# Expert results added to the residual on chip, with TensorE's work on the expert items pipelined

**Profiler page.** The page is one execution under the profiler, slowest core; times in us unless marked ns, Lnnn a source line. Parts: engine busy times, 40 slices in busy tenths (PEclk is TensorE's granted clock), DMA queues, the critical chain, the costliest instruction groups (busy, mean ns, idle before and its releaser), DMA issues.

```text
span 2312.2 us, 25726 instructions
## 1 busy us (share of the span) xinstructions
PE 1856.0 (80%) x8535; PEld 1123.3 (49%) x8535; DVE 858.8 (37%) x1021; ACT 413.3 (18%) x626; POOL 149.6 (6%) x231
## 2 busy tenths in 40 slices
PE   1379989989998999899768877777777877777781
PEld 1258768768786878678643322222222222222220
DVE  6976646645555455433541111111111111111115
ACT  2132332332213221522101000000000000000001
POOL 2000000000000000200000000000000000000000
PEclk8589999999998999899879999999899899989896
DMA  8945445536445444643439999999999999999976
GB/s 335 376 147 182 146 144 178 186 116 221 146 146 187 162 154 159 255 120 124 175 140 418 410 414 409 401 414 402 396 400 411 400 402 398 407 387 395 399 322 240
DMA packets 138711, 648.89 MB, mean 281 GB/s; under 512 B 15808, under 2 KB 15928, under 8 KB 83872
## 3 DMA queue, kind: packets, MB, share of 16 engines
q1 hardware_dynamic: 128384, 608.22, 68.3%
q0 software_dynamic: 10272, 39.97, 5.0%
HBM read 637.08 MB, written 29.92 MB: 288 GB/s over the span
## 4 chain that ended last, share of the span: by engine, by line
PE 48%; DMA 37%; DVE 9%; issue 3%; ACT 1%; POOL 1%; SPq 1%; DVEq 0%; ACTq 0%; POOLq 0%
DMA m_raw<-in_w 34%; PE psum L1372 11%; PE psum L1374 10%; PE psum L1373 10%; PE psum L1618 7%; PE psum L1637 2%; DVE ada_acc L962 2%; DMA ada_raw<-in_w_ada 1%; PE psum L1463 1%; PE psum L1403 1%; PE psum L1512 1%; PE psum L1500 1%; DVE h L1206 1%; PE psum L1384 1%; DMA head_rows<-in_ret_norm_w 1%
## 5 line engine op out<-in xcount | busy, mean ns | idle before, releaser
L1618 PE MATMUL psum<-m_raw,xT 128*64 128x512 f32 x1056 | 482.7, 605 | 111.8 <-DMA m_raw<-in_w 110.3
L1372 PE MATMUL psum<-w_hi,act_hi 128*128 128x512 f32 x1152 | 462.5, 401 | 35.2 <-DVE w_lo L1008 25.8
L1619 PE MATMUL psum<-m_raw,xT 128*64 128x512 f32 x1056 | 485.0, 607 | 0.0
L1374 PE MATMUL psum<-w_hi,act_lo 128*128 128x512 f32 x1152 | 452.2, 393 | 0.0
L1373 PE MATMUL psum<-w_lo,act_hi 128*128 128x512 f32 x1152 | 451.5, 392 | 0.0
L1637 PE MATMUL psum<-m_raw,aT 128*64 128x512 f32 x528 | 303.1, 739 | 115.4 <-DVE aT L1311 115.4
L1618 PEld LDWEIGHTS psum<-m_raw,xT 128*64 128x64 f32 x1056 | 140.2, 139 | 428.3 <-issue 428.0
L1638 PE MATMUL psum<-m_raw,aT 128*64 128x512 f32 x528 | 303.0, 739 | 0.0
L1008 DVE TENSOR_TENSOR w_lo<-w_raw,w_hi 128x1024 fp32r<-128x1024 f32 x144 | 176.2, 1223 | 270.0 <-ACT w_hi L752 267.0
L1372 PEld LDWEIGHTS psum<-w_hi,act_hi 128*128 128x128 f32 x1152 | 218.4, 190 | 85.9 <-issue 31.8
L1297 DVE COPY xT<-psum 128x512 f32<-128x512 f32 x34 | 23.5, 691 | 598.1 <-PE psum L1598 598.1
(11 more groups left out here) (264 smaller groups left out, 1307.6 us busy)
## 6 DMA issues: line engine op xcount, KB each, us to landing
m_raw<-in_w SPq DMA_DIRECT2D x396, 1024.0 KB, 25.2
ada_raw<-in_w_ada SPq DMA_DIRECT2D x128, 512.0 KB, 3.5
w_raw<-in_w_in SPq DMA_DIRECT2D x112, 512.0 KB, 4.6
ada_raw<-in_w_ada SPq DMA_DIRECT2D x32, 1024.0 KB, 7.6
w_raw<-in_w_out SPq DMA_DIRECT2D x32, 512.0 KB, 3.9
y_in<-y_dram SPq DMA_DIRECT2D x8, 1024.0 KB, 13.3
x_st<-in_x POOLq DMA_DIRECT2D x4, 1024.0 KB, 8.7
x<-in_x POOLq DMA_DIRECT2D x4, 1024.0 KB, 9.7
```

The lines of the kernel that those rows point to most:

```text
L1372: mm(psum[:, t, :], act_hi[:, k, tok], wh, start=k == 0, stop=False)
L1374: m = mm(psum[:, t, :], act_lo[:, k, tok], wh, start=False, stop=k == KT - 1)
L1618: mu = mm(psum[0:SLOTS, 4, :], xT[:, k, :], m_raw[c][:, cols], start=k == 0, stop=k == KT - 1)
L1619: mv = mm(psum[SLOTS:P, 4, :], xT[:, k, :], m_raw[c + 1][:, cols], start=k == 0, stop=k == KT - 1)
```

**Old kernel.**

| what | before |
|---|---|
| median of 3 runs | 2311.8 us (2310.12 to 2313.77) |
| the profiled execution's own time | 2313.83 us |
| its span | 2312.2 us |
| mean granted TensorE clock (of full) | 0.911 |
| TensorE busy in the span | 1856.0 us |
| VectorE / ScalarE busy | 858.8 / 413.3 us |
| share of the span of the weight queue (q1) on 16 DMA engines | 68.3% |
| share of the GpSimd queue (q0) | 5.0% |

**Reference program.**

```python
    x = x + g1 * mix
    h2 = rms_norm(x, norm2_w[l]) * (1.0 + sc2) + sh2
    y = hierarchical_moe(h2.reshape(B * S, D), w_coarse[l], b_coarse[l], w_fine[l], b_fine[l], w1[l], w3[l], w2[l])
    x = x + g2 * y.reshape(B, S, D).astype(x.dtype)
...
def expert_block(args):
    x_i, e = args
    return (jax.nn.silu(x_i @ w1[e]) * (x_i @ w3[e])) @ w2[e]
```

**Patch.** TensorE's products of an item are split: the first two pieces of the next item's w1 and w3 are multiplied before this item's w2, the other six after it, and the weights are loaded in that order. The scatter, the DRAM tensor of results and the final pass are gone. In their place VectorE multiplies the result in PSUM by a column of gates and by g2; ScalarE rounds it to fp32r and VectorE takes the remainder into the other 64 partitions, so that y_parts has 128 rows; VectorE compares a row of token numbers with the token of each slot (token_hot, 128x512); and TensorE multiplies this one-hot by y_parts in eight half tiles of two products each, in two alternating pairs of PSUM banks. VectorE adds each half tile to x1. Six of the eight stand between the next item's weight products, two after them. The table now holds tokens and gates for 128 partitions. Stores of x1 follow the last additions. ScalarE copies both halves of xT.

```diff
...
-            def load_item(i, e):
-                for c in range(ITEM_PIECES):
-                    hold(sp, m_used, ITEM_PIECES * (i - 1) + c + 1)
+            def load_body(i, e):
+                for c in range(HEAD_PIECES, UV_PIECES):
+                    hold(sp, body_used, (UV_PIECES - HEAD_PIECES) * (i - 1) + c - HEAD_PIECES + 1)
+                    load_piece(c, e)
...
+            def load_head(i, e):
+                for c in range(HEAD_PIECES):
+                    hold(sp, head_used, HEAD_PIECES * (i - 1) + c + 1)
+                    load_piece(c, e)
...
+            def load_w2(i, e):
+                for c in range(UV_PIECES, ITEM_PIECES):
+                    hold(sp, w2_used, FT * (i + 1) + c - UV_PIECES + 1)
                     load_piece(c, e)
...
-            with sp.Fori(1, NE) as i:
-                load_item(i, i)
+            load_head(1, 1)
+            load_body(1, 1)
+            with sp.Fori(2, NE) as i:
+                load_head(i, i)
+                load_w2(i - 1, i - 1)
+                load_body(i, i)
...
+            e_last = sp.value_load(late_e[0:1, bass.ds(items - NE, 1)], min_val=0, max_val=NE - 1)
+            for c in range(UV_PIECES, ITEM_PIECES):
+                hold(sp, w2_used, FT * items + c - UV_PIECES + 1)
+                load_piece(c, e_last)
+            last = sp.value_load(n_items[0:1, 1:2], min_val=NE - 1, max_val=MAX_ITEMS - 1)
+            for u in range(2 * TT):
+                t, _, cols = half_tile(u)
+                hold(sp, hot_taken, 2 * TT * last + 2 + u + 1)
+                sp.dma_start(out_rows[t][:, cols], x1[:, t, cols]).then_inc(fin_stored, 16)
             hold(sp, xg_in, 16 * items + 32)
-            sp.dma_start(g2_row[:, :], mod_flat[3 * D:4 * D].partition_broadcast(P)).then_inc(g2_in, 16)
-            hold(sp, m_used, ITEM_PIECES * items)
-            hold(sp, y_scattered, 16 * items)
-            y_rows = y_dram.rearrange("(t p k) d -> t p k d", p=P, k=2)
-            for u in range(2 * TT):
-                t, cols = half_tile(u)
-                sp.dma_start(y_in[:, t, :, cols], y_rows[t][:, :, cols]).then_inc(y_back[u], 16)
-            for u in range(2 * TT):
-                t, cols = half_tile(u)
-                sp.wait_ge(fin_ready, u + 1)
-                sp.dma_start(out_rows[t][:, cols], fin[:, t, cols]).then_inc(fin_stored, 16)
             sp.wait_ge(fin_stored, 32 * TT)
...
+            pool.dma_start(token_row[:, :], A["token_row"]).then_inc(add_row_in, 16)
+            for n in range(2):
+                pool.dma_start(g2_row[SLOTS * n:SLOTS * (n + 1), :],
+                               mod_flat[3 * D + D // 2 * n:3 * D + D // 2 * (n + 1)].partition_broadcast(SLOTS)).then_inc(add_row_in, 16)
...
-            def scatter():
-                pool.indirect_dma_start(out=y_dram, out_offset=bass.IndirectOffsetOnAxis(ap=idx_out[:, 0:1], axis=0),
-                                        in_=y_sb[:, :], in_offset=None,
-                                        bounds_check=2 * S - 1, oob_is_err=False).then_inc(y_scattered, 16)
...
+            with pool.Fori(0, items) as i:
                 hold(pool, xgT_done, i + 2)
                 hold(pool, xg_in, 16 * i + 32)
-                pool.tensor_copy(idx_in[:, :], table[:, 0, bass.ds(i + 2, 1)]).then_inc(idx_ready, 1)
-                hold(pool, idx_ready, 2 * i + 3)
+                pool.tensor_copy(idx_in[:, :], table[:, bass.ds(i + 2, 1)]).then_inc(idx_ready, 1)
+                hold(pool, idx_ready, i + 3)
                 gather()
-                hold(pool, y_scattered, 16 * i)
-                pool.sem_inc(y_free, 1)
-                pool.tensor_copy(idx_out[:, :], table[:, 1, bass.ds(i, 1)]).then_inc(idx_ready, 1)
-                hold(pool, idx_ready, 2 * i + 4)
-                hold(pool, y_ready, 2 * i + 4)
-                scatter()
...
-                act.wait_ge(m_used, ITEM_PIECES * i + ITEM_PIECES)
-                act.wait_ge(y_free, i + 1)
-                act.activation(y_sb[:, 0:D // 2].rearrange("p (b n) -> p b n", b=2), psum[0:SLOTS, 0:2, :], ACT.Copy).then_inc(y_ready, 1)
-            for u in range(2 * TT):
-                t, cols = half_tile(u)
-                act.wait_ge(y_back[u], 16)
-                act.activation(fin[:, t, cols], y_in[:, t, 0, cols], ACT.Copy, scale=gates[:, t, 0:1]).then_inc(y0_scaled, 1)
+                act.wait_ge(y_ready, i + 1)
+                for n in range(2):
+                    act.activation(y_parts[0:SLOTS, D // 2 * n:D // 2 * (n + 1)], y_gated[SLOTS * n:SLOTS * (n + 1), :], ACT.Copy).then_inc(y_rounded, 1)
...
-            chain(dve.tensor_tensor(slot_hot[:, :, :], iota_n, per[:, 3, :].unsqueeze(2).broadcast_to([P, 2 * TT, SLOTS]), ALU.is_equal))
+            chain(dve.tensor_tensor(slot_hot[:, :, :], rank_of[:, :].unsqueeze(1).broadcast_to([P, 2 * TT, P]),
+                                    per[:, 3, :].unsqueeze(2).broadcast_to([P, 2 * TT, P]), ALU.is_equal))
...
-            dve.tensor_scalar(table[:, :, :], psum[0:SLOTS, 6, 0:2 * TABLE].rearrange("s (c i) -> s c i", c=2), float(NOWHERE), None,
-                              ALU.add).then_inc(table_ready, 1)
+            chain(dve.tensor_scalar(slot_token[:, :], psum[:, 6, 0:TABLE], float(NOWHERE), None, ALU.add))
+            chain(dve.tensor_copy(slot_gate[:, :], psum[:, 6, TABLE:2 * TABLE]))
+            dve.tensor_scalar(table[:, :], psum[0:SLOTS, 6, 0:TABLE], float(NOWHERE), None, ALU.add).then_inc(table_ready, 1)
...
+            def add_rows(i, u):
+                t, n, cols = half_tile(u)
+                bank = (0, 6)[u % 2]
+                dve.wait_ge(hot_done, 2 * TT * i + u + 1)
+                xv = x1[:, t, cols].rearrange("p (b n) -> p b n", b=2)
+                dve.tensor_tensor(xv, xv, psum[:, bank:bank + 2, :], ALU.add).then_inc(hot_taken, 1)
             with dve.Fori(0, items) as i:
...
-                take_x(i + 1)
...
                 body(dve.tensor_tensor(sig[:, :, :], sig[:, :, :], uvT[:, :, 0, :], ALU.mult))
                 dve.tensor_tensor(aT[:, :, :], sig[:, :, :], uvT[:, :, 1, :], ALU.mult).then_inc(a_ready, 1)
-                dve.wait_ge(m_used, ITEM_PIECES * i + ITEM_PIECES)
-                dve.wait_ge(y_free, i + 1)
-                dve.tensor_copy(y_sb[:, D // 2:D].rearrange("p (b n) -> p b n", b=2), psum[SLOTS:P, 0:2, :]).then_inc(y_ready, 1)
-            done = Chain(dve, dve_chain, links + 3 * items)
-            dve.wait_ge(g2_in, 16)
-            for u in range(2 * TT):
-                t, cols = half_tile(u)
-                f = fin[:, t, cols]
-                dve.wait_ge(y0_scaled, u + 1)
-                done(dve.scalar_tensor_tensor(f, y_in[:, t, 1, cols], gates[:, t, 1:2], f, ALU.mult, ALU.add))
-                done(dve.tensor_tensor(f, f, g2_row[:, cols], ALU.mult))
-                dve.tensor_tensor(f, f, x1[:, t, cols], ALU.add).then_inc(fin_ready, 1)
+                dve.tensor_scalar(token_hot[:, :], token_row[:, :], slot_token[:, bass.ds(i, 1)], None, ALU.is_equal).then_inc(hot_ready, 1)
+                dve.wait_ge(w2_used, FT * (i + 3))
+                dve.scalar_tensor_tensor(y_gated[:, :].rearrange("p (b n) -> p b n", b=2), psum[:, 0:2, :], slot_gate[:, bass.ds(i, 1)],
+                                         g2_row[:, :].rearrange("p (b n) -> p b n", b=2), ALU.mult, ALU.mult).then_inc(y_ready, 1)
+                for n in range(2):
+                    cols = slice(D // 2 * n, D // 2 * (n + 1))
+                    dve.wait_ge(y_rounded, 2 * i + n + 1)
+                    dve.tensor_tensor(y_parts[SLOTS:P, cols], y_gated[SLOTS * n:SLOTS * (n + 1), :], y_parts[0:SLOTS, cols].bitcast(F32),
+                                      ALU.subtract).then_inc(y_split, 1)
+                for u in range(2 * TT):
+                    add_rows(i, u)
...
+            def add_rows(i, u):
+                t, n, _ = half_tile(u)
+                if u == 0:
+                    pe.wait_ge(hot_ready, i + 1)
+                if t == 0:
+                    pe.wait_ge(y_split, 2 * i + n + 1)
+                pe.wait_ge(hot_taken, 2 * TT * i + u + 1)
+                for b in range(2):
+                    m = mm(psum[:, (0, 6)[u % 2] + b, :], token_hot[:, P * t:P * (t + 1)],
+                           y_parts[:, DE * (2 * n + b):DE * (2 * n + b + 1)], start=True, stop=True)
+                m.then_inc(hot_done, 1)
+            def up_gate(i, c, used, between=None):
+                pe.wait_ge(m_in[c], 16 * i + 16)
+                pe.wait_ge(m_in[c + 1], 16 * i + 16)
+                for j in range(4):
+                    k = 4 * (c // 2) + j
+                    cols = slice(DE * j, DE * (j + 1))
+                    mu = mm(psum[0:SLOTS, 4, :], xT[:, k, :], m_raw[c][:, cols], start=k == 0, stop=k == KT - 1)
+                    mv = mm(psum[SLOTS:P, 4, :], xT[:, k, :], m_raw[c + 1][:, cols], start=k == 0, stop=k == KT - 1)
+                    if between is not None and 9 <= k <= 14:
```

(168 more changed lines are left out.)

9 lines of the change are left out of this document (2 added, 7 removed).

**Estimate beforehand.** The prediction took full DMA queues as the bound, 32.6 us of DMA an item. Its sum was 2311.8 - 27 (scatter) - 24 (end, less additions in the last item) + 3 (routing) = 2264 us, range 2247 to 2286.

**Outcome.** New time over old: 0.9757, so faster.

The changed kernel takes 2255.18 us (median of 4 runs, 2254.76 to 2259.41) against 2312.58 us for the kernel before: the ratio is 0.9757, with a 95% interval of 0.974 to 0.9774, so 57.4 us less. 2264 us were forecast. The profiled execution has a span of 2253.8 us, with a mean granted clock of 0.954.

The account below looks back on a forecast made before the run.

Parts of the forecast that it names:

- the longer routing: Routing before the items: wider one-hots and two more table copies while the queue stands still, 3 us lost.
- The scattered rows, within the item stage: Item stage: without the scatter of y, 0.85 us an item is saved, about 27 us over 32 items if the queue stays full.
- The additions inside the stage: Last item: the additions inside it cost about 4 us, taken off the saving of 28 at the end.
- The end: From the last expert product to the end: 46.7 us become 18, saving 28, less about 4 for additions in the last item.
- TensorE: Item stage: sixteen one-hot products at 0.27 us add 4.3 us; TensorE needs some 27 us an item, below 32.
- The interleaving of items: Item stage: the next item's first products cover the wait for aT; no gain in us was given for this.
- the other side: Item stage: TensorE becomes the bound or gets less clock, 1.1 us more per item, 2327 us; slower given 0.06.

**Why the prediction was right, and where 9 us came from.**

The main cause of the measured 57.4 us is DMA time. The sixteen DMA engines are full all through the item stage (share 1.01 before and after), and the rows that the experts' scatter wrote to DRAM no longer take their time from the weights: with the scatter alone left out, the kernel before took 2280.7 us instead of 2314.6. The second cause is the end, 28 us shorter without the reading back, and the third the order of the slots, worth 10 us. The additions on chip and the longer routing took back some 8 and 2 us. One by one:

- **The scattered rows, within the item stage.** The forecast said: the DMA engines are full, the scatter takes half of the GpSimd queue's share, 0.85 us an item, 27 us in all. The mechanism was right and the size a little small. With the scatter alone left out, the time fell by 33.9 us, of which 32 stand in the item stage of the trace and 4 in the end, and the weights' queue rose from 385.7 to 397.5 GB/s, 31.7 us an item instead of 32.6: 7.2 MB of scattered rows less let 10.6 MB of weights more through in 900 us, so the rows cost more than their share of busy time. With the scatter kept but no row in range it took 2282.7 us, so the bytes of the rows cost, not the issuing. The changed kernel's queue ran at 396.5 GB/s. The Trainium skill, "DMA: Bandwidth & Descriptors", "Issuing engines are not separate DMA queues", says that transfers issued by different engines run on the same sixteen DMA engines and interleave; the trace agrees, with the weights' gain of 10.6 MB for the 7.2 MB of rows.
- **The additions inside the stage.** The forecast gave back 4 us for the additions inside the last item. The changed kernel with the slots in plain order has an item stage of 1047.1 us, the kernel before without its scatter, which has neither the additions nor the interleaving, one of 1038.8: 8 us, of which 5 to 6 come after the last weights have landed and the rest from a slightly slower weight queue (396.6 against 397.5 GB/s). So -27 + 4 was -32 + 8, by single traces: two sizes were off and offset each other.
- **The end.** The forecast said 46.7 us become 18: gate, round and split 3.5, eight additions at VectorE's pace 10.5, one last store 4. The trace has 46.6 and 18.4 us: 4.9, 10.0 and 3.5. The same 18.4 us stand in the trace with the slots in plain order, and 46.7 us with TensorE's order alone changed, but no run changed this term alone.
- **The order of the slots.** The forecast's sum has no term for it: it took the queue's mean rate for the item stage and not how evenly the sixteen engines end. In the kernel before about 31 used rows of 64 stood in the lowest partitions, and a few DMA engines worked on for some 14 us after the rest. The change's table of ranks spreads the rows, and the DMA share falls to nothing in 6 us. With the slots back in plain order the changed kernel took 2265.3 us, 10 more. This is the kernel that the forecast of 2264 us had really worked out; that it lies so near is in part luck, by the two sizes above. The same table alone made the kernel before 15.0 us faster (2298.1 us). Why an uneven load holds up the stream is argued, not shown. The Trainium skill, "DMA: Bandwidth & Descriptors", "Why a DMA increments its semaphore by 16 and not by 1", says that only the full count means that all data has landed, one step from each engine; what the trace shows of it is that TensorE's last pieces came late while most engines already stood still. Which engine fetches which row is not in these traces, so the tie from partition to engine is argued too.

**TensorE.** The forecast gave it 27 us of work an item and 5 us of slack. It has more work and less slack. A one-hot product (of the sixteen an item that add the results to the residual) was put at 0.27 us, from a stretch of fp32r products alone; between the expert products a group of two costs 0.81 us (1.67 us from one group to the next, of which a pair of expert products takes 0.86), so 0.40 us each and 6.5 us an item instead of 4.3. The waits that are left sum to 66 us in 900 us, 2.3 us an item. The error did not reach the time, because DMA at 31.7 us an item still bounds.

**The interleaving of items** (the next item's first two weight pieces before this item's w2) was said to cover the wait for aT, the input of the w2 products, which it does: the wait is gone from the list, and the granted clock in the stage is 1.00 instead of 0.91. With the interleaving alone it was 0.95, so the rest of the rise came with the rest of the change, in which TensorE has fewer gaps (busy 832 us of 900, where it was 683 with the interleaving alone). Its worth was not put into numbers, and it depends on what stands around it. Alone, in the kernel before, it gained nothing (2311.6 against 2314.6 us, ratio 0.999, 0.9978 to 1.0002): the waits for aT turned into waits for weights. But the additions on chip could not do without it: with them and the old order of an item the kernel took 2345.9 us, 31 us slower than the kernel before. TensorE then bounds at 34.1 us an item. This is the danger that the forecast named for the other side (TensorE becomes the bound, 2327 us), and the interleaving is what keeps the change clear of it.

The parts do not simply add: the old kernel without scatter still had the long foot of low DMA share, and the slot order gave 15 us with the scatter and 10 us without it.

**What to carry to other kernels.**

Where DMA engines are full, count what every queue takes from them, and look at the end of the stream as well as at its mean rate: a foot of low DMA share there can mean that the load is uneven, and here, with half of the gathered slots unused, their order alone was worth 10 to 15 us of 2300. Moving a result from DRAM to the chip pays with the DMA time that it frees, but only while the engine that takes the work over stays below the bound; sum that engine's time with prices from its new neighbourhood, waits and lost clock included. An interleaving that gains nothing by itself can be what makes the next step pay.

**What the runs showed of the hardware.**

- Scatters whose indices are all out of range cost almost nothing: 33 of them, with some 2240 packets in 900 us, left the kernel 2 us from the one without scatter (2282.7 and 2280.7 us, intervals overlapping). Yet the profile page's figure for bytes written to HBM seems to count such rows: it was 29.92 MB with no row in range, as in the kernel before, and 12.62 MB without scatter. The DMA view's bytes (7.93 MB against 15.12) tell what was moved.
- fp32r products with 512 columns add 0.40 us each when two of them, with their own stationary tile, stand between fp32 products on half of the columns of the array (1.67 us from group to group, of which 0.86 for the fp32 pair), and 0.27 us among their like (75 in 20 us).
- 7.2 MB of scattered rows less let 10.6 MB of weights more through full DMA engines in 900 us.
- The granted clock of TensorE was 0.91 in the stage with a wait of 3.5 us for aT once per item, 0.95 with that wait gone but 207 us of waits for weights in 900 us, up to 3.2 us long, and 1.00 with 66 us of waits, up to 2.1 us long. After a wait of some 4 us it was 0.50, and products took 0.84 us instead of 0.42.
